# Samples' x in a buffer of its own, two buffers for rotary keys, key turns behind the first half of the values, and x, latents and rotary keys laid out by group in memory

## The diff under test

Five things. The samples' x has a tensor of its own, loaded in one DMA into its own buffer XS, and the prompt's 16 chunks rotate through XC. In device memory x, the latents and the rotary keys lie by group, so that each partition's part of a chunk is one piece (8 KB for x and latents, 1 KB for keys) where it was four (2 KB, 256 bytes; 256 bytes for the samples' x, now 4 KB). The rotary keys have two buffers. Wk and Wgq wait for earlier chunks. In the GLA blocks the key turn stands behind the first half of the values.

```diff
@@ -149,7 +149,8 @@
...
 
-    xT_nat = din("xT_nat", [16, 128, NNAT])
+    x_nat = din("x_nat", [4, 128, 8192])
+    x_smp = din("x_smp", [128, 1024])
     xT_own = din("xT_own", [16, 128, NOWN])
@@ -181,8 +182,10 @@
...
     y_out = dout("y_out", [16, 128, NOWN])
-    ckv_out = dout("ckv_out", [512, NNAT])
-    kr_out = dout("kr_out", [NNAT, 64])
+    ckv_out = dout("ckv_out", [4, 128, 2048])
+    ckvs_out = dout("ckvs_out", [128, 256])
+    kr_out = dout("kr_out", [128, 1024])
+    krs_out = dout("krs_out", [64, 64])
     gp_out = dout("gp_out", [4, 128, 256])
@@ -217,6 +220,8 @@
...
         XC = [A.at(R0 + 88704 + 8192 * i, (4, 512), F32) for i in range(7)]
+
+        XS = A.at(R0 + 3 * 4224, (16, 64), F32)
         XB = [R0 + 88704, R0 + 121472]
@@ -227,7 +232,7 @@
...
         GTT = A.at(mx + 29440, (2112,), BF16)
-        KRA = A.at(mx + 33664, (4, 64), F32)
+        KRA = [A.at(mx + 33664, (4, 64), F32), A.at(RT.base + 3072, (4, 64), F32)]
         KRB = A.at(mx + 16384, (4, 32), F32)
@@ -288,7 +293,10 @@
...
         def x_of(gi, k):
-            return XC[(gi * 4 + k // 4) % 7].v(k % 4, slice(0, GW[GRP[gi]]))
+            return XC[((gi - 1) * 4 + k // 4 + 5) % 7].v(k % 4) if gi else XS.v(k)
+
+        def x_loaded(gi, k):
+            return at(f"ld_x{((gi - 1) * 4 + k // 4) % 8}", gi) if gi else at("ld_xs")
 
@@ -303,35 +311,36 @@
...
 
+            sp.dma_start(out=XS.v(), in_=x_smp.rearrange("p (k t) -> p k t", k=16)).then_inc(*sig("ld_xs", 0, 16))
+
             def load_x(n):
-                gi, kg = divmod(n, 4)
-                g = GRP[gi]
+                g, kg = divmod(n, 4)
                 if n >= 7:
-                    pi, pk = divmod(n - 7, 4)
-                    sp.wait_ge(*at("d_xn", (pi, pk * 4 + 3)))
-                sp.dma_start(out=XC[n % 7].v(slice(None), slice(0, GW[g])), in_=xT_nat[kg * 4:kg * 4 + 4, :, GS[g]].rearrange("k p t -> p k t")).then_inc(*sig(f"ld_x{n % 8}", gi, 16))
+                    pg, pk = divmod(n - 7, 4)
+                    sp.wait_ge(*at("d_xn", (pg + 1, pk * 4 + 3)))
+                sp.dma_start(out=XC[(n + 5) % 7].v(), in_=x_nat[g][:, kg * 2048:(kg + 1) * 2048].rearrange("p (k t) -> p k t", k=4)).then_inc(*sig(f"ld_x{n % 8}", g + 1, 16))
 
...
                 if g < 4:
-                    sp.dma_start(out=kr_out[GS[g], :].rearrange("(s p) c -> p s c", p=128), in_=KRA.v()).then_inc(*sig("st_kr", gi, 16))
+                    sp.dma_start(out=kr_out[:, g * 256:(g + 1) * 256].rearrange("p (s c) -> p s c", c=64), in_=KRA[gi % 2].v()).then_inc(*sig(f"st_kr{gi % 2}", gi, 16))
                 else:
-                    sp.dma_start(out=kr_out[GS[g], :], in_=KRA.v(0, p=slice(0, 64))).then_inc(*sig("st_kr", gi, 16))
+                    sp.dma_start(out=krs_out, in_=KRA[gi % 2].v(0, p=slice(0, 64))).then_inc(*sig(f"st_kr{gi % 2}", gi, 16))
                 sp.wait_ge(*at("d_ko", (gi, 3)))
-                sp.dma_start(out=ckv_out.rearrange("(m p) t -> p m t", p=128)[:, :, GS[g]], in_=KO[gi % 2].v(slice(None), slice(0, GW[g]))).then_inc(*sig(f"st_ckv{gi % 2}", gi, 16))
+                sp.dma_start(out=(ckv_out[g] if g < 4 else ckvs_out).rearrange("p (m t) -> p m t", m=4), in_=KO[gi % 2].v(slice(None), slice(0, GW[g]))).then_inc(*sig(f"st_ckv{gi % 2}", gi, 16))
 
...
             sp.dma_start(out=RMF.v(p=slice(0, 64)), in_=rowm).then_inc(*sig("ld_c3", 0, 16))
-            for n in range(7, 15):
+            for n in range(7, 11):
                 load_x(n)
             store_latents(0)
-            for n in range(15, 19):
+            for n in range(11, 15):
                 load_x(n)
             store_latents(1)
-            load_x(19)
+            load_x(15)
             for gi in range(2, 5):
@@ -347,7 +356,8 @@
...
             sp.wait_ge(*at("st_ckv1", 3))
-            sp.wait_ge(*at("st_kr", 4))
+            sp.wait_ge(*at("st_kr0", 4))
+            sp.wait_ge(*at("st_kr1", 3))
             for g in range(4):
@@ -357,9 +367,9 @@
...
             pool.dma_start(out=WGA.v(), in_=w_ga_p).then_inc(*sig("ld_w7", "ga", 16))
-            pool.wait_ge(*at("d_xn", (3, 15)))
+            pool.wait_ge(*at("d_xn", (3, 11)))
             pool.dma_start(out=Wk.v(), in_=w_k_p).then_inc(*sig("ld_w2", "k", 16))
-            pool.wait_ge(*at("d_xn", (4, 7)))
+            pool.wait_ge(*at("d_xn", (4, 3)))
             pool.dma_start(out=Wgq.v(), in_=w_gq_p).then_inc(*sig("ld_w3", "gq", 16))
@@ -581,8 +591,8 @@
...
             for n, j in enumerate(J):
+                values(n, 0)
                 key_turn(n)
-                values(n, 0)
                 if n:
@@ -648,7 +658,7 @@
...
                         k = 2 * j + e
-                        act.wait_ge(*at(f"ld_x{(gi * 4 + k // 4) % 8}", gi))
+                        act.wait_ge(*x_loaded(gi, k))
                         src = x_of(gi, k)
@@ -675,8 +685,8 @@
...
                     act.wait_ge(*at("p_T", gi - 1))
-                act.copy(out=KTOK.v(slice(0, ns), slice(0, 64), p=ps), in_=KRA.v(slice(0, ns), p=ps)).then_inc(*sig("a_k1", gi))
-                act.copy(out=KTOK.v(slice(0, ns), slice(64, 128), p=ps), in_=KRA.v(slice(0, ns), p=ps)).then_inc(*sig("a_k2", gi))
+                act.copy(out=KTOK.v(slice(0, ns), slice(0, 64), p=ps), in_=KRA[gi % 2].v(slice(0, ns), p=ps)).then_inc(*sig("a_k1", gi))
+                act.copy(out=KTOK.v(slice(0, ns), slice(64, 128), p=ps), in_=KRA[gi % 2].v(slice(0, ns), p=ps)).then_inc(*sig("a_k2", gi))
                 if gi == 0:
@@ -867,17 +877,17 @@
...
                     dve.wait_ge(*at("ld_c2", 0))
-                else:
-                    dve.wait_ge(*at("st_kr", gi - 1))
-                    dve.wait_ge(*at("a_k2", gi - 1))
+                if gi >= 2:
+                    dve.wait_ge(*at(f"st_kr{gi % 2}", gi - 2))
+                    dve.wait_ge(*at("a_k2", gi - 2))
                 x = PS[5].v(slice(0, ns * 80), p=ps).rearrange("p (s c) -> p s c", c=80)
...
                 for e in range(2):
-                    dve.tensor_tensor(out=KRA.v(slice(0, ns), slice(32 * e, 32 * e + 32), p=ps), in0=x[:, :, 32 * e:32 * e + 32], in1=cos, op=ALU.mult).then_inc(*sig("d_ra", (gi, e)))
+                    dve.tensor_tensor(out=KRA[gi % 2].v(slice(0, ns), slice(32 * e, 32 * e + 32), p=ps), in0=x[:, :, 32 * e:32 * e + 32], in1=cos, op=ALU.mult).then_inc(*sig("d_ra", (gi, e)))
                 for e, sign in ((0, -1.0), (1, 1.0)):
                     kb = KRB.v(slice(0, ns), p=ps)
-                    ka = KRA.v(slice(0, ns), slice(32 * e, 32 * e + 32), p=ps)
+                    ka = KRA[gi % 2].v(slice(0, ns), slice(32 * e, 32 * e + 32), p=ps)
                     if e:
@@ -893,6 +903,8 @@
...
                 dve.wait_ge(*at("p_T", gi))
+                if gi == 4:
+                    dve.wait_ge(*at("st_kr1", 3))
                 dve.tensor_copy(out=RT.v(GS[g]), in_=PSB[7].v(slice(0, GW[g]))).then_inc(*sig("d_rt0", gi))
@@ -2012,7 +2024,8 @@
...
         slots = xp[b] if p else np.concatenate([np.zeros((128, D), np.float32), xp[b][:1920]], axis=0)
-        m["xT_nat"] = f32(np.concatenate([slots, xs_c], axis=0).T.reshape(16, 128, NNAT))
+        m["x_nat"] = f32(slots.reshape(4, 512, 16, 128).transpose(0, 3, 2, 1).reshape(4, 128, 8192))
+        m["x_smp"] = f32(xs_c.reshape(64, 16, 128).transpose(2, 1, 0).reshape(128, 1024))
         xo = np.concatenate([xp[b].reshape(16, 128, D)[own].reshape(1024, D), xs_c], axis=0)
@@ -2055,13 +2068,15 @@
...
         y_s[4 * c:4 * c + 4] = yo[1024:1088].reshape(4, 16, D)
-        ck = np.asarray(r["ckv_out"]).T
-        kr = np.asarray(r["kr_out"])
+        ck = np.asarray(r["ckv_out"]).reshape(4, 128, 4, 512).transpose(0, 3, 2, 1).reshape(2048, 512)
+        cks = np.asarray(r["ckvs_out"]).reshape(128, 4, 64).transpose(2, 1, 0).reshape(64, 512)
+        kr = np.asarray(r["kr_out"]).reshape(128, 16, 64).transpose(1, 0, 2).reshape(2048, 64)
+        krs = np.asarray(r["krs_out"])
         if p == 1:
...
             gl_p[0, b] = np.asarray(r["gp_out"])
-        ckv_s[0, 4 * c:4 * c + 4] = ck[2048:2112].reshape(4, 16, 512)
-        kr_s[0, 4 * c:4 * c + 4] = kr[2048:2112].reshape(4, 16, 64)
+        ckv_s[0, 4 * c:4 * c + 4] = cks.reshape(4, 16, 512)
+        kr_s[0, 4 * c:4 * c + 4] = krs.reshape(4, 16, 64)
         gl_s[0, 4 * c:4 * c + 4] = np.asarray(r["gs_out"])
```

## The program it belongs to

```python
a = rms_norm(h, g_pre_mix)
z = a @ w_in            # c_q, c_kv, k_r, q_g, k_g, v_g, g_lr, r_g
c_kv = rms_norm(c_kv, g_kv)          # an output
k_r = apply_rope(k_r, cos, sin)      # an output
log_a = log_sigmoid(g_lr @ w_ga + b_ga) / GATE_TAU
# GLA, block by block
attn = einsum('bthd,btshd,bshd->bhts', qf, decay, kf)
o = einsum('bhts,bshv->bthv', attn, vf) + einsum('bthd,bhdv->bthv', qf * exp(b), S0)
S1 = exp(b_last)[..., None] * S0 + einsum('bshd,bshv->bhdv', kf * exp(b_last - b), vf)
o = rms_norm(o, g_gla) * silu(r_g)
# then attention over latents (prompt, and samples against a cache of 4096), w_out,
# SwiGLU and the per-layer embedding, each behind a norm
```

## Baseline

| what | value |
|---|---|
| time, median of 3 runs | 2227.71 us (2225.28 to 2228.41) |
| the profiled execution: its time / span of its slowest core (core 4) | 2225.01 us / 2223.5 us |
| spans of the 8 cores | 2208.4 to 2223.5 us |
| PE / DVE / ACT busy over the span | 92% / 39% / 28% |
| mean granted TensorE clock, core 4 | 0.980 |
| 0 to 29 us | PE busy 4.56 us, DMA share 0.92, 176 GB/s |
| 29 to 44 us | PE busy 10.60 us, DMA share 1.00, 307 GB/s |
| 44 to 69 us | PE busy 23.46 us, clock 0.81 |
| 69 to 100 us | PE busy 28.88 us, clock 1.00 |
| 160 to 165 us | PE busy 0.00 us, DMA share 0.74 |
| 300 to 400 us | PE busy 91.54 us, clock 0.97 |
| store of latents in the chain of waits | at 134.17 us, 28.51 us |
| loads of Wk / Wgq / Wv, issued at | 130.2 / 144.4 / 166.6 us |
| the same, to landing | 17.4 / 18.1 / 28.3 us |

### One profiled run, no edit

One profiled execution on the slowest core, in us unless ns is written; L12 is line 12 of the kernel. 1 busy time (PEld: TensorE's weight loads), 2 busy tenths in 40 slices (PEclk: granted clock), 3 DMA queues, 4 the chain that ended last, 5 costly groups with the idle time before them and its releaser, 6 DMA issues.

```text
span 2223.5 us, 37763 instructions; the slowest of 8 cores (2208.4 to 2223.5 us)
## 1 busy us (share of the span) xinstructions
PE 2039.1 (92%) x13908; PEld 1231.9 (55%) x13908; DVE 867.5 (39%) x1701; ACT 633.4 (28%) x1282; POOL 107.1 (5%) x189
## 2 busy tenths in 40 slices
PE   4979989999787777779999999999999999999999
PEld 2435544444454444456666666666666666666565
DVE  3767633333355555524652222232222100001563
ACT  2545423332444434425731111111111111111321
POOL 0000000001010000000000000000000000000100
PEclk9999989999999999989999999999999999999999
DMA  8564153264656756465656676634434323432842
GB/s 203 178 134 98 39 114 57 49 125 65 109 85 102 120 94 105 68 198 126 188 127 102 114 118 106 113 71 76 76 68 84 73 55 76 79 69 62 262 138 74
DMA packets 93459, 233.54 MB, mean 105 GB/s; under 512 B 11040, under 2 KB 57120, under 8 KB 83744
## 3 DMA queue, kind: packets, MB, share of 16 engines
q0 software_dynamic: 43728, 157.53, 40.4%
q1 hardware_dynamic: 49552, 73.60, 10.5%
HBM read 353.87 MB, written 44.58 MB: 179 GB/s over the span
## 4 chain that ended last, share of the span: by engine, by line
PE 83%; DVE 6%; issue 5%; DMA 3%; ACT 3%; DVEq 0%; ACTq 0%; SPq 0%
PE ps L1695 54%; PE ps L384 18%; PE ps L1223 8%; PE ps L1315 2%; DMA arena<-xT_nat 2%; DMA ckv_out<-arena 1%; DVE arena L1469 1%; DVE arena L1425 1%; ACT arena L657 0%; ACT arena L1373 0%; DVE arena L1416 0%; DVE arena L1418 0%; ACT arena L661 0%; DMA arena<-st_in 0%; ACT arena L663 0%
## 5 line engine op out<-in xcount | busy, mean ns | idle before, releaser
L1695 PE MATMUL ps<-arena 128*128 128x364 bf16 (+1 forms) x7998 | 1240.5, 317 | 13.0 <-DVE arena L1927 5.8
L1695 PEld LDWEIGHTS ps<-arena 128*128 128x128 bf16 x7998 | 779.9, 98 | 473.3 <-issue 21.2
L384 PE MATMUL ps<-arena 128*128 128x512 bf16 (+8 forms) x2972 | 488.9, 327 | 57.9 <-DVE arena L846 26.1
L384 PEld LDWEIGHTS ps<-arena 128*128 128x128 bf16 (+3 forms) x2972 | 253.2, 106 | 285.4 <-issue 104.6
L1223 PE MATMUL ps<-arena 128*128 128x128 bf16 (+3 forms) x2044 | 260.6, 281 | 25.4 <-DVE arena L1469 18.5
L1898 DVE TENSOR_TENSOR arena<-ps,arena 128x364 f32<-128x364 f32 (+1 forms) x132 | 70.7, 535 | 441.4 <-PE ps L1695 432.5
L1817 ACT ACTIVATE arena<-arena 128x364 f32<-128x364 f32 (+1 forms) x132 | 66.9, 507 | 540.6 <-DVE arena L1898 540.6
L1223 PEld LDWEIGHTS ps<-arena 128*128 128x128 bf16 x2044 | 147.2, 101 | 100.1 <-issue 38.4
L1373 ACT ACTIVATE arena<-ps,arena 128x1024 bf16<-128x1024 f32 (+4 forms) x116 | 104.7, 905 | 163.0 <-DVE arena L1420 92.2
L1921 DVE TENSOR_TENSOR arena<-arena 128x364 f32<-128x364 f32 (+1 forms) x45 | 24.1, 536 | 283.8 <-ACT arena L1832 283.8
L1315 PE MATMUL ps<-arena 128*128 128x128 bf16 x704 | 59.4, 223 | 56.1 <-ACT arena L1373 16.6
(11 more groups left out here) (152 smaller groups left out, 1033.4 us busy)
## 6 DMA issues: line engine op xcount, KB each, us to landing
arena<-w_gu_p POOLq DMA_DIRECT2D x44, 1024.0 KB, 10.0
arena<-w_down_p POOLq DMA_DIRECT2D x15, 1408.0 KB, 9.7
arena<-xT_nat SPq DMA_DIRECT2D x16, 1024.0 KB, 7.1
arena<-c_ckvT POOLq DMA_DIRECT2D x16, 1024.0 KB, 15.3
arena<-c_ckv POOLq DMA_DIRECT2D x16, 1024.0 KB, 11.2
wple_d<-w_ple_p POOLq DMA_DIRECT2D x16, 576.0 KB, 13.2
arena<-wple_d POOLq DMA_DIRECT2D x16, 576.0 KB, 5.8
wo_d<-w_out_p POOLq DMA_DIRECT2D x16, 512.0 KB, 5.8
```

What stands on the lines that cost most here:

```text
L384: return pe.matmul(out, lhsT=lhsT, rhs=rhs, start=start, stop=stop, skip_group_check=True)
L1695: return pe.matmul(out, lhsT=lhsT, rhs=rhs, start=start, stop=stop, skip_group_check=True)
```

## Measured

Faster: a run takes 1.3% less time than it did.

| kernel | median us | ratio to before, 95% interval | spans of the 8 cores in the profiled execution |
|---|---|---|---|
| before | 2228.06 | | 2208.4 to 2223.5 |
| after | 2199.24 | 0.9874 [0.9851, 0.9896] | 2185.2 to 2197.9 |

The change takes off 28.8 us. The profiled execution of after took 2199.39 us; its slowest core is core 3, and core 4 is shown beside it where rows of before are of core 4.

A forecast was written before the change was run, and what follows sets the result against it. The front was taken as bound by TensorE except for three waits; start 8, latent stores 6 and key turns 12 sum to 26 us, so 2227.7 - 26 = 2202 us, 8 in 10 between 2190 and 2213.

The forecast's parts named there:

- Key turns: GLA blocks: sixteen value matmuls cover TensorE's 1.55 us wait for ScalarE's inverse root, eight times; 12 us saved.
- Latent stores: Before the sums: stores in a quarter as many 8 KB pieces land in time, cutting TensorE's 7.71 us idle; 6 us.
- Start: x loads until 42.0 us: 5.1 MB at the later rate saves at most 12.4 us; two thirds taken, 8 us.
- The second rotary buffer: Stores of rotary keys: a second buffer removes waits that ended last nowhere; 0 us.
- The way to slower: Long matmul stages: fewer pauses lower the granted clock by 1.5%, costing some 30 us, ending at 2232 us; slower 0.03.

## Review

### Why the prediction was right, and where a step missed

The measured outcome: 2228.1 us became 2199.2 us, 28.8 us less, and the largest part, almost half, comes because TensorE no longer waits for the inverse root of ScalarE before the key turns (four transposes for each block of the gated linear attention): with the turn put back ahead of the first half of the values, and all else kept, the kernel took 2212.6 us, 13.4 us more. The rest is the store of latents (8.2 us: 2207.4 us with small pieces and the late request of the weights put back together) and the start (7.7 us: 2206.9 us with the samples' x in 256-byte pieces again). Forecast were 2202 us and these same three places, with 12, 6 and 8 us.

- Key turns, forecast 12 us, measured 13.4 us. The mechanism was right. The term took only the pause, 1.55 us eight times. The traces show two blocks at 17.11 us where they took 18.83 us, 1.72 us less: after a pause the four transposes stand in the chain with 0.38 us, in the stream with 0.22 us. Eight times 1.72 us is 13.8 us. On core 4 the first of the eight pauses was 1.12 us and not 1.55 us.
- Latent stores, forecast 6 us, measured 8.2 us. Here a step failed, though the outcome fits. It said that the store lands in time because its pieces are four times as large, and "though Wk and Wgq are asked for some us earlier", as if the earlier request of these two weights were a cost. The earlier request was itself enough: with the small pieces back and the early request kept, the kernel took 2200.7 us; with the late request and the large pieces 2199.9 us; only with both undone 2207.4 us, and then four cores waited 9.3 to 10.2 us for the store. The earlier request lengthens the pause between the two cast loads, in which the store runs alone (from some 2 us, in which 0.73 MB of its 1.18 MB, the keys counted in, went through, to 4 us on core 4). The change had two remedies for one wait. The size is a term that came out too small: of TensorE's 7.71 us of idle time before the sums, the prediction kept 3.3 us as work that stays, and gave 1.6 us to faster matmuls. In the traces of core 4 only 1.71 us of idle time stayed, since VectorE now empties the buffer before TensorE has done its transposes, and the four matmuls of the sums took 1.96 us in place of 3.75 us (granted clock 1.00 in place of 0.53, the level of 1.2 GHz, behind the idle time): 6.0 and 1.8 us, 7.8 in all. What the prediction could not see on one core: only four of the eight had this wait, they were the slowest, and so the time of the kernel got all of it.
- Start, forecast 8 us, measured 7.7 us. The forecast was a bound, that 5.1 MB at the later rate of 307 GB/s would save at most 12.4 us, and two thirds of it; nothing in the rows gave the fraction, and that it came out so near is luck. On core 4 the loads of x ended 4.6 us earlier, and the lead was 7.8 us when the latents of the last prompt group but one were copied out; in between the granted clock was higher as well (0.93 from 38 to 63 us, where 44 to 69 us before had 0.81). The reason behind it was only half said: the prediction took small pieces and the cast of the weights as two causes of the low rate. The traces show them as one: the 256-byte pieces take turns with the 16 KB packets of the cast load (0.03 MB of x in 10 us, and 0.55 MB after the change), and everything else of x is queued behind them. With the samples' x alone in small pieces the kernel took 2206.9 us.
- The second rotary buffer, forecast 0, because it "removes waits that ended last nowhere". That holds for the four slowest cores only. On the other four the wait for the store of the keys, 2.8 to 4.1 us, did end last before, and they were 1.5 to 2.7 us longer there than any core after. No run leaves the second buffer out, so what it is worth once the store of latents is out of the way stays open; with it kept, small pieces and the late request brought the wait for the latents back in full, so it isn't what removed that one.
- The way to slower, a clock lower by 1.5% in the matmul stages, did not come: core 4's mean granted clock went from 0.980 to 0.987, and the 7998 matmuls behind the front took 1240.7 us against 1240.5 us.
- Behind the front nothing was given back or added: the slowest core begins attention 25.7 us earlier and ends 25.6 us earlier (2223.5 to 2197.9 us) in the two profiled executions.

The taking of turns is also what the Trainium skill states in "DMA: Bandwidth & Descriptors", section "Queues, rings and completion order": "each SDMA engine round-robins between the queue rows it has work for, at *packet* granularity". The trace agrees: in the kernel before, 48 packets of a casting load against 48 of a store in 5 us, and 112 against 112 of the x loads in 10 us. With only the samples' x in small pieces it was 96 against 192 in the same 10 us.

### What to carry to other kernels

When a DMA that casts runs beside plain transfers, count the pieces of the plain ones: here each piece waited for about one packet of 16 KB, so whether a turn moves 256 bytes, 2 KB or 8 KB decides whether a transfer lands during the load or behind it. Lay out memory so that each partition's part is one piece, first of all for what stands at the head of the queue, or leave a pause between two large cast loads where a store is awaited, long enough for all of it: here 1.07 MB took 3 us, and where the pause was 2 us the rest needed more than 12 us of turns. One of the two was enough for the store. In an in-order stream, put independent matmuls ahead of an instruction that waits for another engine's two-step result; here eight pauses of 1.55 us, with the transposes that then ran in 0.22 us, were worth 13.4 us, and it added to the rest. Look at every core before you call a wait harmless: the slowest core alone hid a second wait on four others.

### What the runs showed that was not expected

- Which side of a queue's race a core falls on is decided by little: before the change, the weights Wk landing in 15.3 us or in 16.1 us, with the next weights asked for at 14.2 us, parts cores without a wait for the latents from cores with 5.5 to 11.4 us of it. A profile of one core can't show that.
- The issuing queue feels small pieces too. On core 4 SyncE's seven issues of x from 1.98 us on took 19.22 us before, one of them 14.27 us; the seven issues of the prompt's x after, from 2.44 us on, took 5.20 us, and 12.61 us with the samples' x alone in 256-byte pieces ahead of them.
- A store may stay slow and cost nothing: the last store of latents, beside the load of Wv, still took 28.3 us in the kernel after with 8 KB pieces (23.1 us for the last one before), and nothing waited for it.
